# Modulation products on four column groups, the filter network's first layer ahead of them, and the input scaled on ScalarE in the first phase

### What does this kernel compute?

```python
# mod = silu(c) @ w_ada + b_ada, six rows of D for the latents, and the same of c_ctx for the context
hl = x  * (1.0 + sc1)  + sh1          # latent tokens
hc = xc * (1.0 + csc1) + csh1         # context tokens
h = jnp.sin(freq * (z @ w1 + b1))     # hyena_filters
h = jnp.sin(freq * (h @ w2 + b2))
h = jnp.sin(freq * (h @ w3 + b3))
h = (h @ w_out).reshape(L, HY_ORDER, 2, HY_CH)     # times a decaying window
pl, pc = hl @ w_in, hc @ w_in         # D = 1024 to 3456 columns
```

### What does the change do?

Silu(c) is put into a tile of zeros 32 columns wide; product k goes to column group k % 4 of the array (32 columns each) and to the 32 bank rows that belong to it. So each group of weights leaves four partial sums, in bank rows 0, 32, 64 and 96 on. All 128 rows are copied, and a matrix `pick` of four stacked 2x2 identities adds the partial sums while it turns rows into columns. The filter network's first layer is computed ahead of the first group, and VectorE handles a layer ahead of the copy of the group beside it. All of hT is scaled on ScalarE within `modulate`, once all its blocks have landed, and the projection's first weight tile is loaded there too.

```diff
+        wide = m.sb("wide", [P, KD, 32])
+        pick = m.sb("pick", [P, 2])
...
-        two = m.sb("two", [2, 2 * D])
+        two = m.sb("two", [P, 2 * D])
...
                 sp.dma_start(per["hT"][:, k, :], io["hT"][:, k, :]).then_inc(x_in, 16)
-            sp.wait_ge(x_in, 16 * KD)
+            sp.dma_start(per["w_first"][:], io["w_in"][0]).then_inc(first_in, 16)
+            sp.wait_ge(first_in, 16)
...
                 act.activation(h[layer % 2][:], h[layer % 2][:], ACT.Sin).then_inc(mapped, 1)
+            hT = per["hT"]
+            act.wait_ge(dve_did, 3)
+            act.wait_ge(x_in, 16 * KD)
+            for k in range(KD):
+                for a, b, which in ((0, LC, 1), (LC, T, 0)):
+                    act.activation(hT[:, k, a:b], hT[:, k, a:b], ACT.Identity, bias=per["cols"][:, k, which:which + 1],
+                                   scale=per["cols"][:, 8 + k, which:which + 1]).then_inc(scaled, 1)
+            act.wait_ge(scaled, 2 * KD)
...
+            dve.memset(wide[:], 0.0).then_inc(cleared, 1)
+            ident = per["ident"]
+            dve.tensor_tensor(pick[:], ident[:, 0:2], ident[:, 32:34], ALU.add).then_inc(picked, 1)
+            for n in (2, 3):
+                dve.wait_ge(picked, n - 1)
+                dve.tensor_tensor(pick[:], pick[:], ident[:, 32 * n:32 * n + 2], ALU.add).then_inc(picked, 1)
...
+            dve.tensor_copy(wide[:, :, 0:2], sc[:]).then_inc(prepared, 1)
...
             for g in range(4):
-                dve.wait_ge(used, g + 1)
-                dve.tensor_copy(two[:, g * 512:(g + 1) * 512], rps[g % 2][0:2, :]).then_inc(two_taken, 1)
                 if g < 3:
                     layer_argument(g)
+                dve.wait_ge(used, g + 1)
+                dve.tensor_copy(two[:, g * 512:(g + 1) * 512], rps[g % 2][:]).then_inc(two_taken, 1)
...
-            pe.wait_ge(prepared, 1)
+            layer_product(0)
+            pe.wait_ge(prepared, 2)
             for g in range(NG):
                 pe.wait_ge(w_in[g % NS], 16 * (g // NS + 1))
                 if g >= 2:
                     pe.wait_ge(two_taken, g - 1)
                 for k in range(KD):
-                    mm = pe.matmul(rps[g % 2][0:2, :], sc[:, k, :], w[g % NS][:, k, :], start=(k == 0), stop=(k == KD - 1))
+                    r = slice(32 * (k % 4), 32 * (k % 4 + 1))
+                    mm = pe.matmul(rps[g % 2][r, :], wide[:, k, :], w[g % NS][:, k, :], start=(k < 4), stop=(k >= KD - 4),
+                                   tile_position=(0, 32 * (k % 4)))
                 mm.then_inc(used, 1)
-                if g < 3:
-                    layer_product(g)
+                if g < 2:
+                    layer_product(g + 1)
             pe.wait_ge(two_taken, NG)
+            pe.wait_ge(picked, 3)
             for q in range(16):
-                mm = pe.transpose(cps[:, 2 * q:2 * q + 2], two[:, q * P:(q + 1) * P], per["ident"][0:2, 0:2])
+                mm = pe.matmul(cps[:, 2 * q:2 * q + 2], two[:, q * P:(q + 1) * P], pick[:], start=True, stop=True)
...
-        w = [m.sb(f"w{s}", [P, KD, P]) for s in range(2)]
+        w = [per["w_first"], m.sb("w1", [P, KD, P])]
...
+            sp.sem_inc(w_in[0], 16)
+            sp.dma_start(w[1][:], io["w_in"][1]).then_inc(w_in[1], 16)
             for lo, hi, ctx_too in LOOPS:
-                with sp.Fori(lo, hi) as j:
+                with sp.Fori(max(lo, 1), hi) as j:
...
-            pe.wait_ge(h_done, KD)
...
-            for k in range(1, KD, 2):
-                for a, b, which in ((0, LC, 1), (LC, T, 0)):
-                    ins = act.activation(hT[:, k, a:b], hT[:, k, a:b], ACT.Identity, bias=per["cols"][:, k, which:which + 1],
-                                         scale=per["cols"][:, 8 + k, which:which + 1])
-                ins.then_inc(h_done, 1)
...
-            for k in range(0, KD, 2):
-                for a, b, which in ((0, LC, 1), (LC, T, 0)):
-                    ins = dve.tensor_scalar(hT[:, k, a:b], hT[:, k, a:b], per["cols"][:, 8 + k, which:which + 1],
-                                            per["cols"][:, k, which:which + 1], ALU.mult, ALU.add)
-                ins.then_inc(h_done, 1)
```

More of the change, by code:

```diff
@@ L132, in modulate @@
         two_taken, columns = sems("two_taken"), sems("columns")
+        cleared, picked, scaled, first_in = (sems(x) for x in ("cleared", "picked", "scaled", "first_in"))
         block = ctx.enter_context(nc.Block())
@@ L160, in _ @@
                 act.activation(h[layer % 2][:], h[layer % 2][:], ACT.Sin).then_inc(mapped, 1)
+            hT = per["hT"]
[6 more added lines that the diff above has]
+            act.wait_ge(scaled, 2 * KD)
         @block.vector
         def _(dve):
+            dve.memset(wide[:], 0.0).then_inc(cleared, 1)
[4 more added lines that the diff above has]
+                dve.tensor_tensor(pick[:], pick[:], ident[:, 32 * n:32 * n + 2], ALU.add).then_inc(picked, 1)
             dve.wait_ge(acted, 1)
+            dve.wait_ge(cleared, 1)
             dve.tensor_tensor(sc[:], cc[:], sg[:], ALU.mult).then_inc(prepared, 1)
             dve.wait_ge(prepared, 1)
+            dve.tensor_copy(wide[:, :, 0:2], sc[:]).then_inc(prepared, 1)
             dve.tensor_copy(per["silu"][:], sc[:, :, 0]).then_inc(dve_did, 1)
@@ L206, in _ @@
             dve.wait_ge(dve_did, 2)
-            dve.tensor_scalar(per["cols"][:, 8:16, :], per["cols"][:, 8:16, :], 1.0, None, ALU.add)
+            dve.tensor_scalar(per["cols"][:, 8:16, :], per["cols"][:, 8:16, :], 1.0, None, ALU.add).then_inc(dve_did, 1)
             dve.wait_ge(wout_in, 32)
@@ L284, in project @@
         tp = [m.ps(f"tp{s}") for s in range(2)]
-        coef_in, h_done, coef_done, zeroed, z_out = (
-            sems(x) for x in ("coef_in", "h_done", "coef_done", "zeroed", "z_out"))
+        coef_in, coef_done, zeroed, z_out = (
+            sems(x) for x in ("coef_in", "coef_done", "zeroed", "z_out"))
         w_in, summed, copied, convolved, stored = (
@@ L2591, in program @@
         per["hT"] = Mem(nc, early, "early").sb("hT", [P, KD, T])
+        per["w_first"] = Mem(nc, early, "early").sb("w_first", [P, KD, P])
         phases = [modulate, project, hyena, scan, merge, experts, combine]
```

### What does the profiler show before the change?

The page is one execution under the profiler, slowest core; times in us unless marked ns, Lnnn a source line. Parts: engine busy times, 40 slices in busy tenths (PEclk is TensorE's granted clock), DMA queues, the critical chain, the costliest instruction groups (busy, mean ns, idle before and its releaser), DMA issues. The chain is left out here.

```text
span 2988.4 us, 65544 instructions
## 1 busy us (share of the span) xinstructions
PE 2509.9 (84%) x23967; PEld 1388.2 (46%) x23968; DVE 1427.9 (48%) x2181; ACT 768.4 (26%) x1303; POOL 641.7 (21%) x630
## 2 busy tenths in 40 slices
PE   7899999754888888888478762999999999999855
PEld 2444555343777777777234331333333333333322
DVE  4455322475555655555377764333333333333346
ACT  0111111101333333333223220233223332332223
POOL 1000000043434433332134432100100010000053
PEclk9999999976999999999789885999999999999978
DMA  6344211202011111110654424557994379688777
GB/s 246 134 140 140 76 63 48 99 0 75 21 28 31 39 32 32 32 35 18 258 137 123 141 67 176 201 211 258 402 402 174 127 276 393 237 356 338 281 301 282
DMA packets 129270, 480.29 MB, mean 161 GB/s; under 512 B 15992, under 2 KB 49144, under 8 KB 108858
## 3 DMA queue, kind: packets, MB, share of 16 engines
q1 hardware_dynamic: 59306, 315.03, 29.2%
q0 software_dynamic: 27696, 101.56, 9.5%
q10 hardware_dynamic: 42080, 60.89, 5.4%
HBM read 386.62 MB, written 90.80 MB: 160 GB/s over the span
## 5 line engine op out<-in xcount | busy, mean ns | idle before, releaser
L2130 PE MATMUL ex_S<-ex_wgu,ex_xT 128*64 x1280 | 565.2, 594 | 1.9 <-issue 1.0
L336 PE MATMUL prj_acc<-early_hT,prj_w 128*128 128x512 f32 (+1 forms) x1024 | 411.3, 561 | 10.1 <-DVE early_hT L448 10.1
L2130 PEld LDWEIGHTS ex_S<-ex_wgu,ex_xT 128*64 128x64 f32 x1280 | 175.0, 137 | 364.6 <-issue 364.6
L2152 PE MATMUL ex_O<-ex_wd,ex_hidT 128*64 x640 | 294.3, 603 | 20.0 <-ACT ex_hidT L2190 13.7
L2154 PE MATMUL ex_O<-ex_wd,ex_hidT 128*64 128x512 f32 x640 | 294.7, 603 | 0.0
L336 PEld LDWEIGHTS prj_acc<-early_hT,prj_w 128*128 128x128 f32 x1024 | 193.2, 191 | 210.9 <-issue 195.7
L2132 PE MATMUL ex_S<-ex_wgu,ex_xT 128*64 128x512 f32 x640 | 284.0, 597 | 0.0
L2202 ACT COPY ex_wd<-ex_wd 128x2048 f32 x80 | 152.1, 1901 | 510.2 <-issue 435.2
L2132 PE MATMUL ex_S<-route_wgu,ex_xT 128*64 128x512 f32 x640 | 281.2, 592 | 0.0
L2330 DVE COPY ex_y<-ex_O 128x512 f32<-128x512 f32 x160 | 110.7, 692 | 246.7 <-PE ex_O L2154 246.7
L991 PE MATMUL sc_B<-sc_dd,sc_w 64*64 64x64 f32 x3200 | 186.3, 220 | 14.3 <-issue 8.8
(11 more groups left out here) (395 smaller groups left out, 4406.4 us busy)
## 6 DMA issues: line engine op xcount, KB each, us to landing
ex_wgu<-in_w_e_gu SPq DMA_DIRECT2D x64, 2048.0 KB, 9.9
ex_wd<-in_w_e_down SPq DMA_DIRECT2D x64, 1024.0 KB, 10.7
eslots<-ex_y ACTq DMA_DIRECT2D x80, 512.0 KB, 7.6
prj_wa<-in_w_ada POOLq DMA_DIRECT2D x16, 1024.0 KB, 5.1
eslots<-mg_zf SPq DMA_DIRECT2D x32, 512.0 KB, 8.6
prj_w<-in_w_in SPq DMA_DIRECT2D x27, 512.0 KB, 3.4
sc_rk<-u SPq DMA_DIRECT2D x80, 128.0 KB, 3.1
mod_w<-in_w_ada SPq DMA_DIRECT2D x4, 2048.0 KB, 14.5
```

Of the source, the lines that this page charges most:

```text
L336: mm = pe.matmul(acc[s][:, b:b + tn], w[s][:, k, :], hT[:, k, t0:t0 + tn], start=(k == 0), stop=(k == KD - 1))
L2130: pe.matmul(S[s][0:C, :], xT[s][:, k, 0:C], wgu[:, bass.ds(n % GU, 1), k, :].rearrange("p o f -> p (o f)"), start=(k == 0), stop=(k == KD ...
L2152: pe.matmul(bank[0:C, :], hidT[:, k, 0:C], wd[:, bass.ds(n % DN, 1), k, at].rearrange("p o d -> p (o d)"), start=(k == 0), stop=(k == 1))
```

### How long did it take before?

| what | time |
| --- | --- |
| median of 3 runs (lowest, highest) | 3000.82 us (2991.99, 3000.96) |
| profiled execution | 2989.94 us |
| its span in the trace | 2988.4 us |
| PE busy of that span | 2509.9 us, 84% |
| DVE busy | 1427.9 us, 48% |
| ACT busy | 768.4 us, 26% |

### What was expected?

TensorE's modulation groups and filter layers, then ScalarE's scaling, were taken to bound the program's start. With the groups off the path, the projection starts near 67.5 us instead of 84.33; about 17 us go, giving 2984 us, range 2974 to 2994.

### Did it help?

New time over old: 0.9971, so close to no change.

The kernel after takes 2991.39 us (median of 20 runs, 2985.08 to 3000.68) against 3001.77 us before (20 runs, 2989.05 to 3017.23): ratio 0.9971, 95% interval 0.9961 to 0.9981, so it is faster by about 10 us where 17 were forecast. The profiled execution took 2994.47 us, its span 2992.9 us. PE was busy for 2516.3 us of it, DVE 1426.2 us, ACT 774.6 us.

A forecast was written before the change was run, and what follows sets the result against it.

The forecast's parts named there:

- The filter product was taken at 2.4 GHz: First phase: filter product to start near 48 us instead of 57.06 and end near 66 us.
- The start of the projection before, 84.33 us: Baseline from the profile before; the projection was to start near 67.5 us instead, about 17 us saved.
- Four column groups do run side by side: Modulation product: four packed column groups run at once, about 1.8 us a group warm, 3.5 us cold.
- The way to a slower kernel, groups one after another: Modulation groups in turn: cold, 14 us each, about 3024 us; warm, near 2995 us; slower given 0.04.
- The chain of filter layers: Before the filter product: first group at 18.87 us, two more layers about 10 us each, gathering products about 5 us.
- The scaling: All input scaled on ScalarE: 13.2 us from near 51 us, ending near 65 us beside the filters.
- Later phases stay: Everything behind the start of the projection was to remain unchanged, with about 17 us gone.

### Why the direction was right and the gain too large

The main cause of the measured gain: the projection starts earlier. In the usual execution of before, which a second profile caught, and in both profiled ones of after, the filter product runs at 1.2 GHz and takes 27.7 us, and the change brings the start of the projection from 93.98 us to 81.82 us (82.75 us in a second profile). The 12.16 us are 5.35 us of earlier start of the filter product (56.27 to 50.92 us) and 6.84 us less between its end and the projection (10.04 us to 3.20 us, 81.82 less 78.62), less 0.03 us that the product itself took longer; the second part comes since the input is scaled beside the filter product and not behind it. Between the second profiles of the two kernels these microseconds are still there when the scan, a later phase, begins (733.1 us before, 721.3 us after); the phases behind vary by several microseconds from execution to execution, and the ends lie 12.8 us apart. On one chip the median fell by 11.3 us from the 15 executions of before with a low mean clock (3000.55 us) to the kernel after (2989.22 us). Some executions of before keep 2.4 GHz in the filter product, which leaves about 10 us between all medians.

1. **The filter product was taken at 2.4 GHz: the step that failed.** The prediction let it start near 48 us and end near 66 us, from a row of 17.14 us. It started at 50.92 us and took 27.70 us: the granted clock, back at 1.00 by 42 us, had fallen to 0.50 between 46 and 48 us, during the gathering products, which add up the four partial sums ahead of it. The projection was to start at 67.5 us and started at 81.82; of the 14.3 us, 9.7 are this term, 2.9 the later start of the filter product (point 4) and 1.7 the time between its end and the projection (1.5 us allowed, 3.20 measured). With its operands padded with zeros from 64 to 128 rows and all else unchanged, it took 18.90 us, the projection started at 74.01 us instead of about 82, and the kernel took 2983.30 us, 14.7 us less than before on the same chip. So the clock accounts for about 8 us. Filling TensorE's waits with other products did not do it: small fillers (3011.06 us) left the product at 27.70 us, and full-sized ones (3013.82 us) brought the layers ahead of it to 1.93 us, but the clock fell all the same before the product began.

   The Trainium skill, "TensorE: Matmul & The Clock Gate", Part 1, says of the clock that "the default state is throttled, and activity releases the throttle". The trace agrees for the padded product, with a granted clock of 0.50 up to 56 us and 1.00 from 58 us on. For the unpadded product the measurement differs, and it decides: TensorE is recorded as busy throughout, and the clock stays at 0.50 over all of 58 to 71 us.

2. **The start of the projection before, 84.33 us, was taken for that of every execution.** It belongs to the rarer kind, as far as mean clocks can tell. A second profile of the same kernel showed 27.67 us for the filter product and 93.98 us for the projection; 21 of 31 runs on that chip had a mean clock near that of this profile. A sign stood in the first figures: the profiled execution took 2989.94 us, 11 us less than the median from which the 17 us were taken off. This error offset part of the first: 16.8 us were forecast at the projection, 14.3 were lost by its late start, 9.65 were won by the later start before, which makes the 12.16 us over the usual execution. That 2991.39 us still lies in the forecast range of 2974 to 2994 us is luck, as two errors of opposite sign met.

3. **Four column groups do run side by side.** Forecast were 1.8 us a group warm and 3.5 cold; measured were 1.92 us (with full-sized fillers) and 3.64 us, against 7.03 us in turn at 2.4 GHz. The way to a slower kernel, groups one after another, did not come about. The Trainium skill, "TensorEngine Tiling (Array Packing)", Theoretical Speedup, gives up to four times for a dimension of at most 32; 7.03 over 1.92 is 3.7, which agrees.

4. **The chain of filter layers was a little too short.** About 10 us a layer was forecast; from 23.16 to 34.19 us it is 11.03, because a layer's product takes 3.67 us at 1.2 GHz and not 1.93. The gathering products took 5.65 us, forecast 5. Together they moved the filter product's start by about 3 us.

5. **The scaling was right.** 13.10 us from 51.60 us, started by the landing of the input, against 13.2 us from near 51.

6. **"Later phases stay" was not quite so.** From the first to the last start of one scan line 656.8 and 657.5 us passed in two profiles of before, and 654.6 and 651.9 us in two of after. With the modulation products in turn it was 658.2 us with 16 transposes and 652.5 us with 16 small products, recorded as 32, in their place, in a phase whose own code was the same. The other kernels fit, with 653.9 us for packing alone and 649.7 us for the padded product, which have the 32, and 665.4 and 666.1 us with fillers. So in ten profiles it goes with the number of TensorE instructions ahead of it, though not in one direction; why was not settled.

Packing has no single price. Alone in the old order of layers it made the kernel slightly slower (3006.76 us, ratio 1.0019, interval 1.0003 to 1.0036). Taken out of the finished change it cost 4 to 5 us at the projection with as many instructions (86.87 us; 2995.44 us, ratio 0.9996), and 0 to 1 us with transposes (82.78 us), whose time was nevertheless 2999.18 us, ratio 1.0010. The longer scan explains only some of that last loss. Perhaps its products in turn ran at the lower clock in executions that have no trace; this stays open. So does what decides, in the kernel before, which of its executions keep 2.4 GHz in the filter product.

### What carries over to other kernels?

Profile a kernel more than once before pricing a TensorE stage of some tens of microseconds: the same product took 17.14 or 27.67 us in two executions of one kernel, and the difference was as large as the change. When work is taken off TensorE, ask at what clock the rest will run, and put the price at either level into the range. A product on part of the rows that stays at 1.2 GHz is worth one trial with its operands padded with zeros, which cost two memsets on an idle engine here.

### What was not expected of the hardware?

- 27.7 us of products without a pause on 64 rows left the granted clock at 0.50, though in the first profile of before the same products ran for 17.14 us at 1.00: here 64 rows kept a clock that was up and did not raise one that was down. The same products on 128 rows, half of them zeros, from 51.81 us on, took it to 1.00 by 58 us, and the projection of the kernel after, from 81.82 us on, did so by 88 us.
- The granted clock of a stretch reads 1.00 ahead of its first change in a profile: it is 1.00 for 7 to 19 us both in the kernel after, whose first filter layer took 3.67 us there, and with full-sized fillers, where that layer took 1.93 us. The time of equal products is the safer reading early in a program.
- The scan phase varied by 16 us between kernels (649.7 us with the padded filter product to 666.1 us with full-sized fillers in the first phase, from the first to the last start of one line), though its own code is the same.
